# Decay-gate columns joined to the value projection, in a two-layer gated-attention and token-mixing step

**Trace summary.** The page is one execution under the profiler, slowest core; times in us unless marked ns, Lnnn a source line. Parts: engine busy times, 40 slices in busy tenths (PEclk is TensorE's granted clock), DMA queues, the critical chain, the costliest instruction groups (busy, mean ns, idle before and its releaser), DMA issues.

```text
span 595.1 us, 20157 instructions; the slowest of 8 cores (592.4 to 595.1 us)
## 1 busy us (share of the span) xinstructions
PE 573.3 (96%) x7432; PEld 462.1 (78%) x7468; DVE 428.4 (72%) x958; ACT 337.3 (57%) x683; POOL 214.5 (36%) x240
## 2 busy tenths in 40 slices
PE   6899999999999999999999999999999999999995
PEld 4446887766777667787777888888888888888885
DVE  3485687778777787766757977777777777777764
ACT  3586573886667866665665245444444444444442
POOL 1004401422333213331444345444454444444332
PEclk9799999999999999999999999999999999999999
DMA  8999904666677776335557730211121111211012
GB/s 226 335 327 271 182 5 142 187 205 178 162 214 233 180 221 173 139 108 107 121 99 153 166 143 37 74 70 63 65 72 71 63 70 63 76 66 66 31 65 72
DMA packets 26433, 78.85 MB, mean 132 GB/s; under 512 B 2977, under 2 KB 5665, under 8 KB 26338
## 3 DMA queue, kind: packets, MB, share of 16 engines
q1 hardware_dynamic: 18864, 66.60, 32.5%
q0 software_dynamic: 6784, 10.49, 12.5%
q10 hardware_dynamic: 690, 0.48, 0.3%
HBM read 61.30 MB, written 26.74 MB: 148 GB/s over the span
## 4 chain that ended last, share of the span: by engine, by line
PE 93%; DMA 2%; DVE 2%; issue 2%; ACT 1%; SPq 0%; DVEq 0%; ACTq 0%
PE ps L461 51%; PE ps L454 29%; DMA main<-w_gla 2%; PE ps L519 1%; PE ps L692 1%; PE ps L591 1%; PE ps L601 1%; PE ps L609 1%; PE ps L594 1%; PE ps L627 1%; PE ps L635 1%; PE ps L538 1%; PE ps L528 1%; PE ps L570 1%; PE ps L578 1%
## 5 line engine op out<-in xcount | busy, mean ns | idle before, releaser
L461 PE MATMUL ps<-main 128*128 128x128 bf16 x5440 | 319.2, 219 | 0.2
L461 PEld LDWEIGHTS ps<-main 128*128 128x128 bf16 x5440 | 309.5, 98 | 5.4 <-issue 0.8
L454 PE MATMUL ps<-main 128*128 128x512 bf16 x780 | 181.1, 380 | 7.9 <-issue 2.8
L454 PEld LDWEIGHTS ps<-main 128*128 128x128 bf16 x816 | 76.4, 98 | 88.5 <-issue 7.2
L1133 ACT ACT_TABLE_LOAD x16 | 20.5, 1283 | 119.0 <-DVE main L1509 119.0
L1772 POOL TENSOR_TENSOR main<-main 128x1024 bf16<-128x1024 f32 x13 | 30.9, 2375 | 150.8 <-ACT main L1030 146.4
L1799 POOL TENSOR_TENSOR main<-main 128x512 f32<-128x512 f32 x15 | 19.1, 1273 | 104.7 <-ACT main L1149 104.7
L1084 ACT ACTIVATE main<-ps 128x256 bf16<-128x256 f32 x64 | 23.6, 384 | 52.6 <-PE ps L594 52.6
L1794 POOL TENSOR_TENSOR main<-main 128x512 bf16<-128x512 f32 x33 | 42.1, 1280 | 10.6 <-DVE main L1558 4.3
L1762 POOL TENSOR_TENSOR main<-main 128x512 f32<-128x512 f32 x30 | 38.1, 1269 | 21.3 <-ACT main L1020 21.3
L1505 DVE BATCH_NORM_STATS2 main<-ps 128x6 f32<-128x512 f32 x34 | 23.6, 697 | 29.8 <-PE ps L454 29.8
(11 more groups left out here) (144 smaller groups left out, 763.7 us busy)
## 6 DMA issues: line engine op xcount, KB each, us to landing
main<-w_gla SPq DMA_DIRECT2D x24, 512.0 KB, 10.7
main<-x SPq DMA_DIRECT2D x17, 512.0 KB, 4.9
main<-st SPq DMA_DIRECT2D x16, 512.0 KB, 9.1
x_kept<-main SPq DMA_DIRECT2D x16, 512.0 KB, 8.3
sts<-main SPq DMA_DIRECT2D x16, 512.0 KB, 3.9
main<-w_cmlp POOLq DMA_DIRECT2D x32, 256.0 KB, 9.0
main<-x_kept SPq DMA_DIRECT2D x16, 512.0 KB, 4.0
y<-main SPq DMA_DIRECT2D x15, 512.0 KB, 2.8
```

Source lines behind the costliest of these rows:

```text
L454: done = pe.matmul(ps[:, 0:512], lhsT=hT[:, kt, :], rhs=w3[:, kt, c0:c0 + 512], start=(kt == 0), stop=(kt == 7))
L461: done = pe.matmul(ps[:, col(r)], lhsT=w3[:, kt, c0 + r * 128:c0 + r * 128 + 128], rhs=hT[:, kt, :], start=(kt == 0), stop=(kt == 7))
```

**Old kernel.**

| | before |
|---|---|
| time, median of 3 runs | 596.76 us (596.1 to 597.7) |
| profiled execution, slowest core | 595.1 us span |
| all cores, span | 592.4 to 595.1 us |
| granted TensorE clock, mean by core | 0.990 to 0.996 |
| PE busy | 573.3 us (96%) |
| DVE busy | 428.4 us (72%) |
| ACT busy | 337.3 us (57%) |
| POOL busy | 214.5 us (36%) |

**Reference program.**

```python
GLA_IN_WIDTH = 2 * GLA_KW + 2 * GLA_VW + GLA_GATE_RANK      # 512+512+1024+1024+16
proj = h @ w_in
q, k, v, gate, a_low = jnp.split(
    proj, [GLA_KW, 2 * GLA_KW, 2 * GLA_KW + GLA_VW, 2 * GLA_KW + 2 * GLA_VW], axis=-1)
gate_logit = (a_low @ w_a_up + b_a_up).astype(jnp.float32)
log_a = (jax.nn.log_sigmoid(gate_logit) / GLA_GATE_TAU).reshape(bsz, t, GLA_HEADS, GLA_DK)
o, s_new = gla_chunked(q, k, v, log_a, s0, math.gcd(t, GLA_CHUNK))
o = rmsnorm(o, g_onorm).astype(h.dtype)
o = o.reshape(bsz, t, GLA_VW) * jax.nn.silu(gate)
return o @ w_out, s_new
```

**Change tried.** From tile 5 on the gate's 16 weight columns stand in the projection's weights ahead of the values, and the normalised tile is the stationary operand for them too: one group of 272 columns (16 of the gate, 256 of values), one of 512 and one of 256. The gate comes out with tokens on partitions. VectorE copies its 16 columns to a small bf16 tile whose column 16 is 1 and the others 0, transposes that in blocks of 32 by 32, and multiplies by a mask, so that each block of 32 tokens stands in its own 32 partitions and the four blocks share one contraction with weights and bias repeated four times. ScalarE empties the values in three pieces instead of two, the first of them ahead of the softplus. Tiles 0 to 4 keep the old way.

```diff
 NPRO = 4
+NFU = 5
 NDIR = 4
...
     wA_base = pa.off
-    w_in_A = pa.alloc([8, 3 * D], BF16)
+    w_in_A = pa.alloc([8, 3 * D + 16], BF16)
     wA_end = pa.off
...
     aT = [pa.alloc([128], BF16) for _ in range(2)]
+    a_tok = pa.alloc([32], BF16)
+    a_turn = pa.alloc([32], BF16)
     dmask_p = pa.alloc([512], BF16)
...
     v_pe, v_act = [sem("v0_pe"), sem("v1_pe")], [sem("v0_act"), sem("v1_act")]
+    va_pe, va_act, atok_dve, aturn_dve = sem("va_pe"), sem("va_act"), sem("atok_dve"), sem("aturn_dve")
     g_pe, g_act = [sem("g0_pe"), sem("g1_pe")], [sem("g0_act"), sem("g1_act")]
...
             "alow": lambda: (alow_dve, t + 1),
+            "va": lambda: (va_act, t - NFU + 1),
+            "vc": lambda: (v_act[1], t + 1),
             "gu": lambda: (sp_act, 2 * t + 1),
...
         b, kp = wA_parts(i)
-        c0 = b * 512
+        c0 = b * 512 + (16 if b > 1 else 0)
         return w_in_A[:, 2 * kp:2 * kp + 2, c0:c0 + 512]
...
             ps = fresh(pe, "v", (t, j))
-            project(ps, hT_buf(t), w_in_A, 1024 + j * 512, 2 + j if t == 0 else None).then_inc(v_pe[j], 1)
+            project(ps, hT_buf(t), w_in_A, 1040 + j * 512, 2 + j if t == 0 else None).then_inc(v_pe[j], 1)
+
+        def project_cols(ps, hT, c0, n):
+
+            for kt in range(8):
+                done = pe.matmul(ps[:, 0:n], lhsT=hT[:, kt, :], rhs=w_in_A[:, kt, c0:c0 + n], start=(kt == 0), stop=(kt == 7))
+            return done
+
+        def gla_va(t):
+            ps = fresh(pe, "va", t)
+            if t == NFU:
+                pe.wait_ge(alow_cast, 2)
+            wait_h(pe, t)
+            project_cols(ps, hT_buf(t), 1024, 272).then_inc(va_pe, 1)
+
+        def gla_vb(t):
+            ps = fresh(pe, "v", (t, 0))
+            project_cols(ps, hT_buf(t), 1296, 512).then_inc(v_pe[0], 1)
+
+        def gla_vc(t):
+            ps = fresh(pe, "vc", t)
+            project_cols(ps, hT_buf(t), 1808, 256).then_inc(v_pe[1], 1)
 
...
             ps = fresh(pe, "g", (t, j))
-            project(ps, hT_buf(t), w_in_A, 2048 + j * 512, 4 + j if t == 0 else None).then_inc(g_pe[j], 1)
+            project(ps, hT_buf(t), w_in_A, 2064 + j * 512, 4 + j if t == 0 else None).then_inc(g_pe[j], 1)
 
...
             pe.wait_ge(v_act[1], t + 1)
+            if t >= NFU:
+                pe.wait_ge(va_act, t - NFU + 1)
             if not first:
...
             gla_S(s - 1)
-            gla_alow(s)
-            gla_v(s, 0)
+            gla_va(s)
+            gla_vb(s)
             gla_gate_up(s)
-            gla_v(s, 1)
+            gla_vc(s)
             if s == S1:
...
 
+        def gla_va(t):
+            act.wait_ge(va_pe, t - NFU + 1)
+            act.wait_ge(atok_dve, t - NFU + 1)
+            act.wait_ge(S_pe, vs_tenant(t))
+            act.activation(out=v_buf(t)[:, 0:256], in_=banks[bk("va", t)][:, 16:272], func=AF.Copy).then_inc(va_act, 1)
+
+        def gla_vb(t):
+            act.wait_ge(v_pe[0], t + 1)
+            act.activation(out=v_buf(t)[:, 256:768], in_=banks[bk("v", (t, 0))][:, 0:512], func=AF.Copy).then_inc(v_act[0], 1)
+
+        def gla_vc(t):
+            act.wait_ge(v_pe[1], t + 1)
+            act.activation(out=v_buf(t)[:, 768:1024], in_=banks[bk("vc", t)][:, 0:256], func=AF.Copy).then_inc(v_act[1], 1)
+
         def gla_gate(t, j):
...
         for q in range(1, 4):
-            act.dma_start(out=waug_st[32 * q:32 * q + 16, :], in_=gwau_d[0:16, :]).then_inc(wau_in, 16)
+            act.dma_start(out=waug_st[32 * q:32 * q + 17, :], in_=gwau_d).then_inc(wau_in, 16)
         act.wait_ge(init_pool, 2)
...
                 sample_cast(2 * (s - S0))
+            gla_va(s)
             gla_softplus(s)
-            gla_v(s, 0)
-            gla_v(s, 1)
+            gla_vb(s)
+            gla_vc(s)
             norm_sq(s + 2)
...
 
+        def setup_alow_cols():
+            dve.wait_ge(alow_cast, 1)
+            dve.tensor_copy(out=w_in_A[:, :, 1024:1040], in_=alow_w[:, :, 0:16]).then_inc(alow_cast, 1)
+
+        def gla_alow_turned(t):
+            n = t - NFU + 1
+            dve.wait_ge(va_pe, n)
+            if t == NFU:
+                dve.wait_ge(init_pool, 10)
+            dve.tensor_copy(out=a_tok[:, 0:16], in_=banks[bk("va", t)][:, 0:16]).then_inc(atok_dve, 1)
+            dve.wait_ge(atok_dve, n)
+            dve.transpose(out=a_turn[:, :], in_=a_tok[:, :]).then_inc(aturn_dve, 1)
+            dve.wait_ge(aturn_dve, n)
+            dve.wait_ge(gu_pe, t - 1)
+            dve.tensor_tensor(out=aT[t % 2].rearrange("p (a b) -> p a b", a=4),
+                              in0=a_turn.unsqueeze(1).to_broadcast([128, 4, 32]),
+                              in1=rmask4.unsqueeze(2).to_broadcast([128, 4, 32]), op=ALU.mult).then_inc(alow_dve, 1)
+
         def gla_scan(t):
...
         cast_A(23)
+        setup_alow_cols()
         gla_qe(1)
...
             gla_x1(3 if s == 5 else s - 2, 1)
-            gla_alow(s)
+            gla_alow_turned(s)
             gla_P(s - 1)
...
         pool.memset(dmask_s.rearrange("p (a b) -> p a b", b=8)[:, :, 0:1], 0.0).then_inc(init_pool, 1)
+        pool.memset(a_tok[:, :], 0.0).then_inc(init_pool, 1)
+        pool.wait_ge(init_pool, 9)
+        pool.memset(a_tok[:, 16:17], 1.0).then_inc(init_pool, 1)
 
...
     c[:, 256:384] = np.where(same & (s <= t), 1.0, 0.0)
+    c[:, 388:392] = np.where((s // 32) == np.arange(4)[None, :], 1.0, 0.0)
     c[:, 384:388] = np.where(((s // 8) % 4) == np.arange(4)[None, :], 1.0, 0.0)
```

More of the change, by code:

```diff
@@ L172, in build @@
     mask_p, mask_s = cst[:, 128:256], cst[:, 256:384]
-    bmask4 = cst[:, 384:388]
+    bmask4, rmask4 = cst[:, 384:388], cst[:, 388:392]
     R8 = cst[:, 392:520]
@@ L340, in build @@
     bank_of, holder, pe_clock, free_at = {}, [None] * 8, [0], [0] * 8
-    PE_NS = {"ws": 500, "wsum": 1000, "ones": 200, "alow": 150, "gu": 230, "v": 1730, "g": 1730, "q": 1790, "k": 1790,
+    PE_NS = {"va": 940, "vc": 880, "ws": 500, "wsum": 1000, "ones": 200, "alow": 150, "gu": 230, "v": 1730, "g": 1730, "q": 1790, "k": 1790,
              "kT": 230, "sc": 230, "o": 440, "S": 220, "ogT": 450, "out": 1790, "Ss": 220, "oTs": 300, "os": 440,
              "ogTs": 450, "outs": 1790, "vv": 1730, "gg": 1790, "u": 1790, "mix": 230, "y": 1790, "onesf": 200}
-    KEPT_NS = {"ws": 1500, "wsum": 16000, "ones": 1300, "alow": 600, "gu": 3000, "v": 2000, "g": 7000, "q": 1600, "k": 1600,
+    KEPT_NS = {"va": 2600, "vc": 2000, "ws": 1500, "wsum": 16000, "ones": 1300, "alow": 600, "gu": 3000, "v": 2000, "g": 7000, "q": 1600, "k": 1600,
                "kT": 900, "sc": 1500, "o": 5200, "S": 3500, "ogT": 1400, "out": 2600, "Ss": 3500, "oTs": 1500, "os": 6000,
```

**Effect.** New time over old: 1.0179, so slower.

| | before | after |
|---|---|---|
| time, median of 5 runs | 597.32 us (596.1 to 597.7) | 608.02 us (607.6 to 608.1, one run 707.1) |
| ratio to before | | 1.0179 (95% interval 1.0165 to 1.0194) |
| span of the cores in the profiled execution | 592.4 to 595.1 us | 603.5 to 606.1 us |
| DVE busy | 428.4 us | 441.9 us |

The change makes the kernel 10.7 us slower. The page of after has another chain than the earlier trace rows; here are its chain by engine and by line.

What follows compares the result with a forecast made beforehand. It took TensorE to bound the gated-attention stage. A saving of 0.27 us a tile, eaten by a new wait for VectorE's gating, left 12 times about 0.05 us more, +0.6 us: 597.3 us, range 594.2 to 600.2.

Steps and rivals of the forecast that it cites:

- the opening one: Gated-attention stage: TensorE bounds it, 93% of the chain, so only its time or a new wait counts in 12 tiles.
- The saving of TensorE: Each changed tile: dropping decay-gate matmuls saves 0.34 us, extra columns and instructions cost about 0.07 us; net 0.27 us.
- The new wait that was to eat the saving: Before TensorE's transposes in each changed tile: output gating ends 1.3 to 1.5 us later, against a slack of 1.37 us.
- The delay of VectorE: Before the state update: values end about 0.73 us later, three dependent instructions add 0.55 to 0.8 us.
- the term of 0.27 to 0.47 us a turn for the wait: At the transposes: TensorE, 0.27 us ahead, would wait and start 0 to 0.2 us later than before.
- The way in which the prediction would have kept the whole saving: VectorE's three small instructions take about 0.5 us together, gating ends in time: 594.0 us; chance of faster 0.27.

**Why the prediction was wrong.**

The prediction was about no change: 597.3 us, 0.6 us above the 596.76 us that it started from, with a range of 594.2 to 600.2. The time was 608.02 us, ratio 1.0179 (1.0165 to 1.0194).

**The main cause lies outside the loop, in a line of the diff that the prediction did not price.** The gate's expansion weights are loaded at the start by four small copies, of 17, 16, 16 and 16 rows; the change made all four 17 rows long. A copy of 16 rows is spread over 16 DMA engines, one of 17 rows goes row by row through one. The four then stand in line behind each other, and the last landed at 28.1 us instead of 13.7 us. VectorE's cast of these weights waited 12.1 us for it, the casts of the projection weights stood behind that cast, and TensorE waited for them for 12.2 us, 10.4 us of it in one piece, where it had waited for 1.6 us before. The loop's turn 5 started at 110.8 us instead of 98.8 us. With these three longer copies as the only edit the kernel before took 610.1 us, against 598.42 us without them beside it. The changed kernel with each of them cut in 16 rows and 1 row took 597.98 us, 0.11% under the kernel before.

**The step that failed first** is the opening one, that only TensorE's time or a new wait of TensorE in each of the 12 turns counts. The sum had no term for the start of the kernel, where the change lost 12.0 us. The step was drawn from the chain's 93% of TensorE, which is an average over the whole span. In the first 30 us TensorE is busy for 21.7 us, and there loads and casts set the time. One row of 2 KB more in each of three copies looked like nothing by its bytes.

**The saving of TensorE was right, 0.27 us a turn forecast and 0.26 us measured.** The turns went from 18.38 to 18.12 us. The first value piece, the expansion and the rest took the time that columns and instructions gave.

**The new wait that was to eat the saving did not come.** The prediction had VectorE's output gating end 1.3 to 1.5 us later and TensorE's transposes wait for it. The delay of VectorE was a little oversized: the state update starts 2.55 us after the four state matmuls begin (244.22 - 241.67), where it was 1.28 us (232.01 - 230.73), 1.27 us more, and the gating ends 1.18 us later against the same matmuls (5.77 instead of 4.59 us). The three small instructions took 0.17, 0.21 and 0.29 us, and 0.91 us from the first's start to the state update, within the estimate. The transposes' weight load did get 0.30 us of idle time in front of it. But the matmuls lost nothing: before, the weight load started 0.21 us ahead of its first transpose (236.69 against 236.90 us), after only 0.03 us ahead (247.56 against 247.59 us). The delay came out of that lead, which the prediction did not count, as it took the start of the weight load for the start of the transposes. With half of the state update moved ahead of the gate, the idle time vanished and the turn stayed at 18.12 us. So the term of 0.27 to 0.47 us a turn for the wait should have been zero. The lead alone would not have made it so: with the gating 1.3 to 1.5 us later the load would have started at 247.68 us or later, and the transposes would have lost an estimated 0.1 to 0.3 us. The way in which the prediction would have kept the whole saving, three small instructions in about 0.5 us, did not come true either: they took 0.91 us, and the saving stayed. Over all turns the loop is 1.24 us shorter, less than 12 times 0.26 us, because turn 5 is 1.42 us longer.

**The wait of turn 5 was not foreseen.** The first value piece keeps its bank until ScalarE has copied it, where the old gate tile was free after one short VectorE instruction, and a fixed list gave the same bank to the first half of the output gate, with three other results in between. TensorE waited 1.8 us there, once. With another bank that wait went away and only 0.4 us of the turn's length came back, since other waits stood behind it.

**What to carry to other kernels.**

Read every line of a diff, the set-up too, and ask of each load that changes its number of rows whether that number still divides evenly among the 16 DMA engines: 17 rows cost 5 us where 16 cost little, and a copy of 16 and one of 1 put it right. A small load matters when an engine that works in order waits for it with other work behind. And idle time in front of a weight load is not idle time of TensorE: compare the matmuls' own starts, or the length of a whole turn, before calling it a wait.

**What the runs showed of the hardware.**

- One row of 2,048 bytes takes a DMA engine 0.084 us, but in the loaded first 28 us rows of a one-engine copy followed each other by some 0.24 us, about 5 us for 17 rows, while the 4 KB packets of the weight stream had a median of 0.159 us. That the rows take turns with that stream's packets on the same engine fits these numbers; it was not tested.
- Three dependent small VectorE instructions of 0.17, 0.21 and 0.29 us took 0.91 us up to the start of the next one, 0.24 us more than the three durations; their starts are 0.28 and 0.38 us apart.
- With TensorE waiting at the start, the granted clock was at its lower level, 1.2 GHz, from 17.6 to 34.7 us, where before it was so from 15.8 to 22.6 us. In both it fell during a wait of TensorE (of 1.84 us up to 16.46 us before, of 2.74 us up to 18.45 us after) and rose while its matmuls ran without a wait. The Trainium skill's page "TensorE: Matmul & The Clock Gate", part 1, says that the default state is the throttled one and that activity releases it; the rows here agree in direction. The same matmuls, the last before the rise, took 5.01 us before and 5.07 us after, so between these two cores the clock added nothing.
